# One layer of a hybrid encoder trunk on one core: norms by Ln and Exp, an earlier expert group, and a reordered start

**Profiler page.** How to read it: one execution, slowest core, us unless ns; L and a number is a source line. 1 busy time by engine, 2 the same in 40 slices (tenths; PEclk the granted TensorE clock), 3 DMA queues, 4 the chain that set the end, 5 groups by cost and what they waited for, 6 DMA issues and landing times.

```text
span 5492.0 us, 97471 instructions
## 1 busy us (share of the span) xinstructions
PE 5383.6 (98%) x38884; PEld 5261.8 (96%) x38884; DVE 2371.2 (43%) x3903; ACT 747.3 (14%) x1659; POOL 2790.8 (51%) x1576
## 2 busy tenths in 40 slices
PE   7999999999999899999999999999999999999997
PEld 7999999999999899999999999999999999999997
DVE  6953332222521699386454333333333333333335
ACT  3420001011100100386000000000000000000001
POOL 3554444444555456433555555555555555555554
PEclk9999999999999999999999999999999999999999
DMA  2332222233343222355333222222222222222222
GB/s 100 98 114 79 73 77 85 93 97 112 116 161 104 80 84 91 109 193 184 120 137 119 100 92 93 102 94 94 100 91 94 102 94 101 92 92 102 94 94 89
DMA packets 231738, 568.81 MB, mean 104 GB/s; under 512 B 53776, under 2 KB 103184, under 8 KB 226320
## 3 DMA queue, kind: packets, MB, share of 16 engines
q1 hardware_dynamic: 231440, 564.18, 30.2%
HBM read 491.01 MB, written 73.10 MB: 103 GB/s over the span
## 4 chain that ended last, share of the span: by engine, by line
PE 96%; DVE 2%; issue 1%; ACT 0%; DMA 0%; SPq 0%; POOL 0%; DVEq 0%; ACTq 0%; POOLq 0%
PE ps L1648 90%; PE aux L1971 2%; PE aux L1808 2%; DVE nt L1024 0%; PE aux L1694 0%; PE aux L1932 0%; PE aux L1719 0%; PE ps L1679 0%; PE aux L1877 0%; DVE oa L1486 0%; DVE xl L1030 0%; DVE rst L1002 0%; DVE mg L1024 0%; DVE xp L297 0%; PE aux L1879 0%
## 5 line engine op out<-in xcount | busy, mean ns | idle before, releaser
L607 POOL CAST wh<-wr 128x1024 fp32r<-128x1024 f32 x782 | 834.9, 1068 | 2600.9 <-PE ps L1648 1506.0
L609 POOL TENSOR_TENSOR wl<-wr,wh 128x1024 fp32r<-128x1024 f32 x782 | 1941.8, 2483 | 62.6
L1648 PE MATMUL ps<-xp,wh 128*128 128x288 f32 (+1 forms) x7488 | 1812.4, 324 | 1.9 <-ACT gl L950 1.9
L1648 PE MATMUL ps<-yp,wh 128*128 128x432 f32 (+1 forms) x6144 | 1614.2, 336 | 5.9 <-DVE yp L298 5.9
L1648 PE MATMUL ps<-xp,wl 128*128 128x288 f32 x4544 | 1328.1, 292 | 0.0
L1648 PEld LDWEIGHTS ps<-xp,wh 128*128 128x128 f32 x7488 | 1234.0, 188 | 21.9 <-ACT gl L950 2.1
L1648 PE MATMUL ps<-yp,wl 128*128 128x288 f32 x4096 | 1207.3, 295 | 2.0 <-issue 2.0
L1648 PEld LDWEIGHTS ps<-yp,wh 128*128 128x128 f32 x6144 | 1042.2, 188 | 27.1 <-DVE yp L298 6.1
L1648 PE MATMUL ps<-xh,wh 128*128 128x288 f32 x3296 | 992.9, 301 | 1.8 <-DVE yt L1306 1.8
L1648 PE MATMUL ps<-xl,wh 128*128 128x288 f32 x3296 | 973.5, 295 | 0.0
L1648 PE MATMUL ps<-xh,wl 128*128 128x288 f32 x3296 | 970.0, 294 | 0.0
(11 more groups left out here) (273 smaller groups left out, 3841.8 us busy)
## 6 DMA issues: line engine op xcount, KB each, us to landing
wr<-in_w SPq DMA_DIRECT2D x786, 512.0 KB, 3.3
gates_s<-gbuf SPq DMA_DIRECT2D x12, 3072.0 KB, 11.8
gtile<-gates_s SPq DMA_DIRECT2D x32, 1152.0 KB, 5.7
hid_s<-gl SPq DMA_DIRECT2D x28, 288.0 KB, 4.4
gl<-hid_s SPq DMA_DIRECT2D x28, 288.0 KB, 3.7
qkv<-qkv_s SPq DMA_DIRECT2D x9, 768.0 KB, 4.9
mg<-in_x SPq DMA_DIRECT2D x4, 1152.0 KB, 10.9
qkv_s<-lo SPq DMA_DIRECT2D x16, 288.0 KB, 3.0
```

The costliest lines, as they stand in the source:

```text
L607: pool.tensor_copy(high[u][:, :, :], wr[u][:, :, :]).then_inc(S["hi_done"], 1)
L609: pool.tensor_tensor(low[u][:, :, :], wr[u][:, :, :], high[u][:, :, :].bitcast(F32), ALU.subtract).then_inc(S["lo_done"], 1)
L1648: mm_ = pe.matmul(two(out) if len(moving.shape) == 3 else out, weights[w][:, t, :], moving, start=first and t == tiles_[0] and not more, s ...
```

**Old kernel.**

| what | value |
|---|---|
| median of three runs | 5490.22 us (5489.88 to 5493.12) |
| profiled execution, its own time | 5493.79 us |
| its span | 5492.0 us |
| mean granted TensorE clock | 0.992 |
| PE busy | 5383.6 us (98%) |
| PEld busy | 5261.8 us (96%) |
| DVE busy | 2371.2 us (43%) |
| ACT busy | 747.3 us (14%) |
| POOL busy | 2790.8 us (51%) |
| chain of waits that ended last | PE 96%, DVE 2%, issue 1% |
| mean HBM traffic over the span | 103 GB/s |

**Computes.**

```python
def rms_norm(x, g):                                 # three times: before the mixers, before the experts, at the end
    return x * rsqrt(mean(x * x) + EPS) * g

def l2_norm(x):                                     # q and k, 8 heads each of 128
    return x * rsqrt(sum(x * x) + EPS)

def token_mixers(xn, ...):
    proj = xn @ w_in                                # short convolution, q k v, z, beta, a, two gates
    q, k, v = split(silu(causal_dwconv(dn_qkv)))
    q, k = l2_norm(q) * DK ** -0.5, l2_norm(k)
    o = gated_delta_chunked(q, k, v, beta, g, s0, 64)   # 9 chunks of 64 tokens, decays exp(gc_i - gc_j)
    y_dn = (rms_norm(o) * silu(z)) @ w_br_dn
    return (sigmoid(gate_sc) * y_sc + sigmoid(gate_dn) * y_dn) @ w_o

def peer(x, ...):                                   # 128 x 128 experts, 16 of them for a head and token
    gate, idx = softmax(topk(product_keys(x @ w_q)))
    hid = gelu(x @ u_tab[idx])
    return (hid * gate) @ v_tab[idx]                # here: all experts, with gates that are mostly zero
```

**Change tried.**

- The three norms (`norm`) and the head norms (`l2_root`, `l2_scale`) compute the inverse root as Exp(-0.5 Ln x) on ScalarE with one Newton step in three DVE operations; before it was Sqrt on ScalarE, a DVE reciprocal and a Newton step. The output norm (`go_*`) keeps the old form.
- The first norm's squares are added on VectorE and summed by one `whole_sum`, as the other norms' were already; before, TensorE summed each of the 16 squares.
- The first two weight pieces are loaded ahead of x. GpSimd splits the first pieces of the first and of the query stage in another order into the same buffers, and waits for the added squares ahead of the third.
- The first head's sum stands inside the second q product, where it stood ahead of it.
- The decays of a chunk are spread over partitions once (the matmul against `ones2` is gone); VectorE subtracts from the two halves of the other spread, in four operations of 64 partitions instead of two of 128.
- The first output-norm sums stand after the second gate product instead of the first.
- Group 0's hidden values are computed ahead and kept like those of groups 1 to 7. The last four kept products (of group 7) move behind the gate matrices, where VectorE gates group 0 meanwhile.

```diff
-KEPT = (EARLY - 1) * G2
-PLAIN = KEPT - NTB
+KEPT = EARLY * G2
+COVER = G2
+PLAIN = KEPT - COVER - NTB
 # sync
+        load(0, 0)
+        load(0, 1)
         for q in range(4):
             sp.dma_start(mg[:, ks, :], x_in[:, ks, :]).then_inc(S[f"x_in{q}"], 16)
-        for p in range(4):
-            load(p // 2, p % 2)
+        load(1, 0)
+        load(1, 1)
...
+        loads(HPU, 2)
+        for u in range(2):
+            sp.wait_ge(S[f"gates_kept{u}"], 16 * NTB // 2)
         gate_load(0, 0)
+        for u in range(2):
+            sp.wait_ge(S[f"hid_kept{u}"], 16 * (KEPT - COVER) // 2)
+            hidden_load(0, u)
+        cover_store(0)
         loads(HPU + 1, 2)
         gate_load(1, 1)
-        loads(HPU + 2, 4)
+        hidden_load(0, 2)
+        hidden_load(0, 3)
+        cover_store(1)
+        loads(HPU + 2, 2)
+        cover_store(2)
+        loads(HPU + 3, 2)
+        cover_store(3)
 # gpsimd
-        def two_products(i):
-            for u in range(2):
-                split(i, u, wh, wl, 2 * i + u - 1 if i else None)
-            for u in range(2):
-                split(i + 1, u, fh, fl, None)
-            for u in range(2):
-                split(i + 2, u, wh, wl, 2 * i + u + 1)
+        def two_products(i, c):
+            split(i, 0, wh, wl, 2 * i - 1 if i else None)
+            split(i, 1, fh, fl, None)
+            pool.wait_ge(S["sq_added"], (KD - 1) * (c + 1))
+            split(i + 1, 0, fh, fl, None)
+            split(i + 1, 1, wh, wl, 2 * i if i else None)
+            split(i + 2, 0, wh, wl, 2 * i + 1)
+            split(i + 2, 1, wh, wl, 2 * i + 4)
 # scalar
         def norm(c):
             act.wait_ge(S["norm_ms"], c + 1)
-            act.activation(rst[:, :], ms[:, :], ACT.Sqrt).then_inc(S["norm_root"], 1)
+            act.activation(rst[:, :], ms[:, :], ACT.Ln).then_inc(S["norm_root"], 1)
+            act.wait_ge(S["norm_root"], 2 * c + 1)
+            act.activation(rst[:, :], rst[:, :], ACT.Exp, scale=-0.5).then_inc(S["norm_root"], 1)
...
         def l2_root(m, u):
             act.wait_ge(S["l2_ss"], m + 1)
-            act.activation(lq[u][:, :], ln[u][:, :], ACT.Sqrt).then_inc(S["l2_root"], 1)
+            act.activation(lq[u][:, :], ln[u][:, :], ACT.Ln).then_inc(S["l2_root"], 1)
+            act.wait_ge(S["l2_root"], 2 * m + 1)
+            act.activation(lq[u][:, :], lq[u][:, :], ACT.Exp, scale=-0.5).then_inc(S["l2_root"], 1)
...
+        def cover(k):
+            u = k % 2
+            if k >= 2:
+                act.wait_ge(S[f"hid_kept{u}"], 16 * (KEPT - COVER) // 2 + 16 * (k // 2))
+            act.wait_ge(S["piece_used"], 2 * (HPU + k) + 2)
+            act.activation(halves(cg[u][:, :]), both(u), ACT.Gelu).then_inc(S[f"evacuated{u}"], 1)
 # vector
         def norm(c):
-            wait("norm_sum", KD + c)
+            wait("norm_sum", c + 1)
             dve.tensor_scalar(halves(ms[:, :]), aux[:, 0:2, 0:HT], 1.0 / D, EPS, ALU.mult, ALU.add
                               ).then_inc(S["norm_ms"], 1)
-            wait("norm_root", c + 1)
-            refined(ms[:, :], rst[:, :], "norm_step", 4 * c)
-            dve.tensor_tensor(ms[:, :], ms[:, :], rst[:, :], ALU.mult).then_inc(S["norm_inv"], 1)
+            wait("norm_root", 2 * c + 2)
+            dve.scalar_tensor_tensor(ms[:, :], ms[:, :], -0.5, rst[:, :], ALU.mult, ALU.mult
+                                     ).then_inc(S["norm_step"], 1)
+            wait("norm_step", 2 * c + 1)
+            dve.tensor_tensor(ms[:, :], ms[:, :], rst[:, :], ALU.mult).then_inc(S["norm_step"], 1)
+            wait("norm_step", 2 * c + 2)
+            dve.scalar_tensor_tensor(ms[:, :], ms[:, :], 1.5, rst[:, :], ALU.add, ALU.mult
+                                     ).then_inc(S["norm_inv"], 1)
...
+        for k in range(KD):
+            add_square(0, k)
         norm(0)
...
-            wait("gcb_ps", n + 1)
-            dve.tensor_tensor(heads(pp[:, :]), heads(quads(1, 0)), per_token("gcum", n), ALU.subtract
-                              ).then_inc(S["masked_raw"], 1)
-            dve.tensor_tensor(heads(el[:, :]), per_token("gcum", n), heads(quads(1, 0)), ALU.subtract
-                              ).then_inc(S["masked_raw"], 1)
+            wait("egb_ps", n + 1)
+            for g in range(2):
+                own = lambda t: heads(side(t, g))
+                mine = side(small["gcum"], g)[:, bass.ds(n * HQ, HQ)].unsqueeze(2).to_broadcast([C, HQ, C])
+                dve.tensor_tensor(own(pp), own(quads(2 + g, 0)), mine, ALU.subtract).then_inc(S["masked_raw"], 1)
+                dve.tensor_tensor(own(el), mine, own(quads(2 + g, 0)), ALU.subtract).then_inc(S["masked_raw"], 1)
 # tensor
-        for k in range(KD):
-            norm_sum(0, k, k % 2, k == 0, k == KD - 1)
+        whole_sum(0)
...
-                product(HPA + 2 * i, 0, 0, i, apart(xh, xl), 2)
+                if isinstance(i, int):
+                    product(HPA + 2 * i, 0, 0, i, apart(xh, xl), 2, middle=lambda: l2_sum(0, 0))
+                else:
+                    product(HPA + 2 * i, 0, 0, i, apart(xh, xl), 2)
...
             pe_wait(S["gu_done"], n + 1)
-            pe.matmul(quads(1, 0), ones2[:, :], lm[:, :], start=True, stop=True).then_inc(S["gcb_ps"], 1)
...
             product(HPD + 4 * i, 0, 0, EV_D[0] + 2 * i, apart(xh, xl), 2)
+            later = 2 if isinstance(i, int) else 1
+            for m in range(1, later):
+                product(HPD + 4 * i + m, 0, m % 2, EV_D[m % 2] + 2 * i + m // 2, apart(xh, xl), 2)
...
-        hidden(HPU, EV_U[0], EV_U[1])
+        for k in range(COVER):
+            product(HPU + k, 0, k % 2, EV_U[k % 2] + k // 2, by_halves(xp), 2)
```

More of the change, by code:

```diff
@@ L174, in trunk_program @@
     upper2 = r.take("upper2", [128, 128])
-    ones2 = r.take("ones2", [128, 128])
     r = Region(at["L"] + CH, chunk_limit)
@@ L247, in trunk_program @@
     mm = [r.take(f"mm{i}", [128, T]) for i in range(2)]
+    cg = idxT[0:2]
     gl_at = (idx_at - 2 * CH) // 64 * 64
@@ L560, in hidden_load, with cover_store @@
         def hidden_load(g, k):
-            sp.wait_ge(S["m_done"], G2 * g + k - 1)
-            sp.dma_start(gl[k % 2][:, :], hid_d[G2 * (g - 1) + k, :, :]).then_inc(S[f"gl_in{k % 2}"], 16)
+            if g or k >= 2:
+                sp.wait_ge(S["m_done"], G2 * g + k - 1)
+            sp.dma_start(gl[k % 2][:, :], hid_d[G2 * g + k, :, :]).then_inc(S[f"gl_in{k % 2}"], 16)
+        def cover_store(k):
+            u = k % 2
+            sp.wait_ge(S[f"evacuated{u}"], EV_U[u] + k // 2 + 1)
+            sp.dma_start(hid_d[KEPT - COVER + k, :, :], cg[u][:, :]).then_inc(S[f"hid_kept{u}"], 16)
+        loads(HPU, 2)
+        for u in range(2):
+            sp.wait_ge(S[f"gates_kept{u}"], 16 * NTB // 2)
         gate_load(0, 0)
+        for u in range(2):
+            sp.wait_ge(S[f"hid_kept{u}"], 16 * (KEPT - COVER) // 2)
+            hidden_load(0, u)
+        cover_store(0)
         loads(HPU + 1, 2)
         gate_load(1, 1)
-        loads(HPU + 2, 4)
+        hidden_load(0, 2)
[5 more added lines that the diff above has]
+        cover_store(3)
         for g in range(EARLY - 1):
+            if g == EARLY - 2:
+                for u in range(2):
+                    sp.wait_ge(S[f"hid_kept{u}"], 16 * KEPT // 2)
             hidden_load(g + 1, 0)
@@ L624, in on @@
                     split(i, u, wh, wl, 2 * i + u - 1)
-        two_products(P_A // 2)
+        two_products(P_A // 2, 0)
         on(P_A // 2 + 3, P_F // 2)
-        two_products(P_F // 2)
+        two_products(P_F // 2, 1)
         on(P_F // 2 + 3, N_PIECES // 2)
@@ L634, in square @@
         def square(c, k, u):
[L636 to L639, removed]
+            if k >= 2:
+                act.wait_ge(S["sq_added"], (KD - 1) * c + max(1, k - 2))
             act.activation(sq[u][:, :], mg[:, k, :], ACT.Square).then_inc(S["norm_sq"], 1)
@@ L755, in _ @@
             act.activation(halves(csg[u][:, :]), both(1 - u), ACT.Silu).then_inc(S[f"evacuated{1 - u}"], 1)
-        for u in range(2):
-            act.wait_ge(S[f"kept_z{u}"], 16)
         def fill(k, kind, i):
@@ L795, in delta @@
             fill(0, kind, i)
+            if isinstance(n, int) and n == 0:
+                for u in range(2):
+                    act.wait_ge(S[f"kept_z{u}"], 16)
             fill(1, kind, i)
@@ L956, in hidden, with first_high @@
                 act.wait_ge(S["m_done"], G2 * g + k - 1)
-                gelu(q, G2 * (g - EARLY + 1) + k)
+                gelu(q, G2 * (g - EARLY) + k)
                 act.wait_ge(S["m_done"], G2 * g + k + 1)
                 act.activation(p_high(yp, G2 * par + k), halves(mm[q][:, :]), ACT.Copy).then_inc(S["m_hi"], 1)
[L962 to L966, removed]
+        def cover(k):
+            u = k % 2
+            if k >= 2:
+                act.wait_ge(S[f"hid_kept{u}"], 16 * (KEPT - COVER) // 2 + 16 * (k // 2))
             act.wait_ge(S["piece_used"], 2 * (HPU + k) + 2)
[L968 to L971, removed]
```

(69 more changed lines are left out.)

19 lines of the change are left out of this document (7 added, 12 removed).

**Estimate beforehand.** TensorE, busy 98% of the span, was taken to bound the kernel. Terms of 5.4 + 6.7 + 6.5 + 6.8 + 2.6 + 8.8 = 36.8 us, less 2 us for GpSimd's splits, gave 5455.4 us, range 5446 to 5466.

**Effect.** Faster: a run takes 0.56% less time than it did.

The changed kernel took 5460.89 us (median of four runs, 5456.44 to 5463.9) against 5491.67 us before: a ratio of 0.9944, 95% interval 0.9933 to 0.9956, or 30.8 us less. The forecast was 5455.4 us with a range of 5446 to 5466.

A forecast was written before the change was run, and what follows sets the result against it.

The forecast's parts named there:

- an allowance: Whole kernel: 2 us taken off the summed gain for GpSimd's splits beside the norm chain.
- The head norms were called free: Head norms: VectorE and ScalarE savings lie under TensorE's products and pay nothing.
- The start: First norm: x put off about 3 us, squares only added instead of summed by TensorE; sum about 5.4 us earlier.
- The norms: Three norms on the path: reciprocal and two short operations go, Exp and table load come; 2.2 us each, 6.7 in all.
- GpSimd's order: GpSimd's splits: no gain of their own in the sum, only 2 us taken off for them beside the norm chain.
- The first head's sum: Sum put inside a product: its 4.7 us wait vanishes, with some 1.8 us of lower clock after it; 6.5 us.
- The decays: Chunks: the spread matmul goes, extra VectorE operations lie under two fill products; 6.8 us.
- Group 0 of the experts computed ahead: First values: 5.9 us wait, about 1.9 us between group 0's products and 1 us of lower clock go; 8.8 us.
- The output norm: Output norm: its wait of 2.6 us goes.

**Why the time was in the range, and the steps that were off.**

The kernel took 5460.89 us against 5491.67 us before, 30.8 us less; the forecast was 36.8 us less from its terms, 34.8 with an allowance. That the sum held is luck in part: misses of both signs met. By the marks of the two traces (32.0 us apart in all) the start with its norm gave 6.5 us less than was put down, the chunks 11.2 less and the last norm 1.3 less, while the heads of q and k gave 4.0 more, the second norm 5.6 more and the products with v 3.5 more; the other steps came within 0.7 us each.

**Main cause.** TensorE's products with weights are the same, and what left is mostly waiting at stage borders and the lower clock beside it: 10.5 us from the first product to the end of the heads (5.8 of idle time and 4.7 of busy time, with a granted clock of 0.97 before and 1.00 after), 7.8 from the last output-norm sum to the transposed picks behind the second norm, and 8.9 ahead of the first product with v. Behind the first product TensorE was idle 18.8 us less and busy 12.1 us less, the removed spread of decays included. The shorter inverse roots are what lets the rest stand: with only those of the norms and head norms by Sqrt and reciprocal again the kernel took 5494.06 us, as much as before.

**The head norms were called free; they are not.** The step was that VectorE's and ScalarE's savings there lie under TensorE's products and pay nothing. It failed, and a sum of separate terms can't show it. Against the kernel before it seems right: VectorE was busy 184.6 of 200 us there, under full TensorE. But that kernel also had a 4.7 us wait for the first head's sum, which the change removes. With the old roots and that wait gone, the lengths of VectorE's operations changed (one of 598 ns took 2549, another of 1871 took 513, in all 14.8 us a head instead of 13.1), a head took 15.6 us instead of 13.75, weights were loaded late, and 23.7 us were lost over the heads. With the old head norms and the wait put back, and the three norms left short, the heads ran at 13.75 us again and the kernel took 5469.91 us. So the old head norms can hold the pace beside all other parts of the change; that it is the early wait which lets them is the likeliest reading, as the three norms differ between the two runs too. The change's short head norm leaves VectorE busy only 155.0 of 200 us, and so the removal of the wait could pay.

**The start: 5.4 us expected for the sum, -0.4 measured.** The forecast let x arrive 3 us late and named no pace for the squares; a sum that ends at 24.8 us leaves them at most 0.7 us each, about ScalarE's own time (0.68 us). The first quarter did land 2.9 us later (12.0 us instead of 9.1), but the adds on VectorE came every 0.86 us, since each square waits for an add and each add for a square, and the sum ended at 30.6 us as against 30.2. With x loaded first again nothing was won (5462.33 us): GpSimd's splits then fell among the adds, 14 of them took 17.17 us instead of 11.97, and the first product began at 42.8 us instead of 39.8. So the two early pieces pay for themselves.

**The norms: 2.2 us each.** From the mean square to the first scaled slice the chain took 6.0 us instead of 7.4 at the first norm, 6.2 instead of 8.8 at the second and 5.1 instead of 7.4 at the last: 1.4, 2.5 and 2.3 us, in all 6.2 of the 6.7 put down. The forecast had two short operations leave the chain, and only one did: four short ones stood behind the reciprocal and three remain. The size comes out all the same, as 3.75 and 0.46 us go and 0.68 and 1.28 come. 1.3 of the second are a table load that a removed wait of ScalarE lets start early. One operation of the chain took 1.59 us at the first norm and 1.85 at the second instead of 0.76, beside GpSimd's splits; that is 1.9 us of the 2 us taken off. At the end the sum's product took 2.29 us instead of 1.24, so only 0.9 us of the last norm's gain show. Logarithm and exponential had a table load of 1.28 us each, the second on the path (at 32.12 us in the first norm). The Trainium skill, "ScalarE: Activation LUTs", "Table sets: the hidden batching unit", says that the two have a set in common and need one load. The trace differs, with two loads in each norm and each head norm, and the measurement decides.

**GpSimd's order was given no gain, and it has one of the largest.** With the old order of its splits put back alone, the kernel took 5471.64 us, 10.8 more: 4.1 ahead of the first product, where the splits met the new adds (which the kernel before did not have), 2.6 over the heads and 6.4 around the second norm, with the chunks 3.4 shorter in that run. While the activations are scaled, a VectorE operation with two inputs took 2.65 us instead of 0.46 when it met a split. At the second norm two pieces stood there before and one after:

```profile
1857.15 1.28 POOL L607 CAST wh<-wr 128x1024 fp32r<-128x1024 f32 x1 [20.93 <-PE ps L1679]
...
1858.97 2.65 DVE L297 TENSOR_TENSOR xp<-nt,xp 128x288 fp32r<-128x288 f32 x1
...
1862.74 2.62 DVE L297 TENSOR_TENSOR xp<-nt,xp 128x288 fp32r<-128x288 f32 x1
```

```profile
1841.37 1.13 POOL L627 CAST wh<-wr 128x1024 fp32r<-128x1024 f32 x1 [18.05 <-PE ps L1718]
...
1843.04 2.64 DVE L298 TENSOR_TENSOR xp<-nt,xp 128x288 fp32r<-128x288 f32 x1
```

The scaling took 27.3 us instead of 30.3, and two adds ahead of the sum 1.6 us instead of 3.8. The stretched operations end 0.3 us behind the subtraction of the split beside them (1861.6 and 1861.3 us in the kernel before). The Trainium skill, "SBUF — State Buffer", "SBUF: two separate sides", has VectorE and GpSimd share one pair of ports, which a VectorE operation with two inputs in SBUF or a GpSimd operation that reads SBUF holds to its end while the other waits. The trace agrees.

**The first head's sum, 6.5 us.** About right in size: the wait went from 4.7 to 0.9 us, where it was to vanish. The stage from the first product to the end of the heads took 10.5 us less; with the old head norms and the sum's old place put back it took 6.9 us more, and with GpSimd's old order alone 2.6 more. It paid only with the short inverse roots, as told above.

**The decays, 6.8 us expected, and the chunk stage became 4.4 us longer.** With the removed product put back the stage took 795.1 us instead of 790.9, 4.2 us more; five variants that leave it out took 787.3 to 793.1, so its price is not known more closely than that. But TensorE stopped four times for 2.1 to 2.8 us at the start of chunk iterations, amid products that wait on nothing, and its matmuls ran at 0.44 us instead of 0.29 behind the stop; before there were stops of 2.8, 0.7 and 0.5 us. Six variants of the changed kernel, the one with both spreads among them, had the same four. With 15 products of constants put into TensorE's idle start, two stops of 1.2 and 1.0 us were left, the stage took 777.4 us, and the kernel 5447.53 us. So the stops change with the instructions ahead of the loop, and the edit that removed 30 products at the start may well have moved them; with 30 put back, two stops of 3.2 and 3.3 us were left, not those of the kernel before. The Trainium skill, "Runtime: NRT & Kernel Launch", "Instruction fetch mechanics", says that a taken branch to a target outside the pages held makes the engine wait for a fetch. That could be such a stop, but no trace here shows a fetch at one. The cause of the stops stays open.

**Group 0 of the experts computed ahead, 8.8 us expected, 8.9 between the marks.** The agreement is partly luck. With the group computed behind the gate matrices again the kernel took 5467.5 us, 6.6 more, and the stretch from the last gate matrix to the first product with v 56.5 us instead of 51.2 (before: 60.1). The wait of 5.9 us for the first gated values (yp) came back, so its removal is the change's. The four kept products did cover the gating: nothing waits for the gates. The wait of 1.9 us for the group's hidden values (gl) did not come back, nor did the 3.5 us among the products with v, where the kernel before had a stop of 2.0 us without a record and the kernel after one of 1.4. What removed them wasn't isolated.

**The output norm, 2.6 us.** Right: with its first sums one product later the wait of 2.6 us is gone, and the stage took 3.1 us less between the marks.

**What to carry to other kernels.**

When an engine off the critical path is over 90% busy in a stage, price its savings together with any edit that removes a wait of the critical engine there, and undo each part of a finished change alone: here the short inverse roots, which were to pay 6.7 us in the norms and nothing in the head norms, took the whole gain of 30.8 us with them when they were undone. Where two engines slow each other, placing their work apart can be worth more than shortening it. And in a kernel of long loops, compare the stops that no semaphore explains before and after; an edit elsewhere may shift them, here by more than the edit in the loop was to gain (13.5 us of stage time against 6.8).

**What the runs showed of the hardware that was not expected.**

- Stops of TensorE of 1.0 to 3.3 us in loops of about 100 us an iteration, which changed in number, place and length with products added ahead of the loop: 9.5 us in four stops without, 6.5 in two with 30, 2.2 in two with 15, and 13.4 us less for the whole kernel in the last case. Variants that shift the loop's start in time by up to 28 us kept the four.
- A GpSimd split of 128x1024 (a cast of about 1.0 us and a subtraction of 2.4) that falls on VectorE's operations of two inputs makes 0.46 us into 2.65 and 0.76 into up to 2.8. One of a single tensor input and a constant (0.60 us) took 2.55 us where it stood beside a split. The reciprocal of 3.75 us kept its length in all kernels that have it.
- Ln followed by Exp took two table loads of 1.28 us, in every norm and head norm.
